# The first two output tiles of each down projection, block by block in turn

## The diff under test

The blocks of the first two output tiles take turns: first block of tile 0, first block of tile 1, second block of tile 0, second block of tile 1, and so on; the other six tiles keep their order. The same list, `DOWN_ORDER`, now gives the order to the loads, to ScalarE's rounding, to GpSimd's subtraction and to TensorE. ScalarE squares tile 0 after it has rounded blocks 3 to 7, and tile 1 after block 8.

```diff
--- before.py
+++ after.py
@@ -55,6 +55,7 @@
 
 
 DOWN_CUTS = [(0, 7), (7, 14), (14, 22)]
+DOWN_ORDER = [(m, b) for b in range(len(DOWN_CUTS)) for m in (0, 1)] + [(m, b) for m in range(2, DC) for b in range(len(DOWN_CUTS))]
 GU_BLOCKS = 2 * FT
 FFN_BLOCKS = GU_BLOCKS + len(DOWN_CUTS) * DC
 LAYER_BLOCKS = 2 * FFN_BLOCKS + NW + DC
@@ -467,7 +468,7 @@
             return in_block(l) + NW
 
         def down_block(l, f, m, b):
-            return ffn_block(l, f) + GU_BLOCKS + m * len(DOWN_CUTS) + b
+            return ffn_block(l, f) + GU_BLOCKS + DOWN_ORDER.index((m, b))
 
         def pair_count(n, i, c):
 
@@ -536,9 +537,9 @@
                         sp.wait_ge(sem(f"block_used{s}"), u + i)
                         sp.sem_inc(sem("slot_seen"), 1)
                         sp.dma_start(RAW[s][:], w_gu_v[q % 2][l, f, :, :, bass.ds((i * 2 + q // 2) * P, P)]).then_inc(sem(f"raw_loaded{s}"), 16)
-                for m in range(DC):
-                    for b, (r0, r1) in enumerate(DOWN_CUTS):
-                        load_block(down_block(l, f, m, b), w_dn_v[l, f, :, r0:r1, m * P:(m + 1) * P], r1 - r0)
+                for m, b in DOWN_ORDER:
+                    r0, r1 = DOWN_CUTS[b]
+                    load_block(down_block(l, f, m, b), w_dn_v[l, f, :, r0:r1, m * P:(m + 1) * P], r1 - r0)
 
             def load_x(i):
                 src = io["x_prompt"][0, i * P:(i + 1) * P, :] if i < PT else io["x_sample"].rearrange("b t n -> (b t) n")
@@ -682,9 +683,9 @@
                 with pool.Fori(WINO_FROM // 2, FT // 2 - 1) as i:
                     for c in (2, 3):
                         sums_low(n, i, c)
-                for m in range(DC):
-                    for b, (r0, r1) in enumerate(DOWN_CUTS):
-                        low(down_block(l, f, m, b), r1 - r0)
+                for m, b in DOWN_ORDER:
+                    r0, r1 = DOWN_CUTS[b]
+                    low(down_block(l, f, m, b), r1 - r0)
 
             for l in range(DEPTH):
                 cross(l * 3)
@@ -723,8 +724,8 @@
                 A(WHI[s][:, 0:n], RAW[s][:, 0:n], ACT.Copy).then_inc(sem(f"hi_ready{s}"), 1)
 
             def round_down(l, f, q):
-                if q < len(DOWN_CUTS) * DC:
-                    m, b = divmod(q, len(DOWN_CUTS))
+                if q < len(DOWN_ORDER):
+                    m, b = DOWN_ORDER[q]
                     r0, r1 = DOWN_CUTS[b]
                     round_weights(down_block(l, f, m, b), r1 - r0)
 
@@ -926,11 +927,11 @@
                         round_down(l, f, 2)
                     row_high(n, r)
                 for m in range(6):
-                    for b in range(3):
-                        round_down(l, f, m * 3 + 3 + b)
+                    for q in (range(3, 8), (8,))[m] if m < 2 else range(3 * m + 3, 3 * m + 6):
+                        round_down(l, f, q)
                     y_square(e, m)
-                for b in range(3):
-                    round_down(l, f, 21 + b)
+                for q in range(21, 24):
+                    round_down(l, f, q)
 
             act.wait_ge(sem("zeroed"), 1)
             for l in range(DEPTH):
@@ -2008,18 +2009,19 @@
                     for c in (1, 2):
                         summed_pair(n, i, c)
                 summed_pair(n, FT // 2 - 1, 1)
-                for m in range(DC - 2):
-                    pe.wait_ge(sem("up_scaled"), n * FT + FT - 1)
-                    if m >= 2:
+                pe.wait_ge(sem("up_scaled"), n * FT + FT - 1)
+                for m, b in DOWN_ORDER:
+                    if m >= DC - 2:
+                        break
+                    if m >= 2 and b == 0:
                         pe.wait_ge(sem("y_copied"), copies_before(e) + m - 1)
-                    for b, (r0, r1) in enumerate(DOWN_CUTS):
-                        blk = down_block(l, f, m, b)
-                        block_ready(blk)
-                        for r in range(r0, r1):
-                            if m == 0:
-                                pe.wait_ge(sem("hidden_split"), n * FT + r + 1)
-                            end = products(m % 2, blk % NSLOT, r - r0, hidden_row(r), r == 0, r == FT - 1)
-                        used(end, blk)
+                    blk, (r0, r1) = down_block(l, f, m, b), DOWN_CUTS[b]
+                    block_ready(blk)
+                    for r in range(r0, r1):
+                        if m == 0:
+                            pe.wait_ge(sem("hidden_split"), n * FT + r + 1)
+                        end = products(m % 2, blk % NSLOT, r - r0, hidden_row(r), r == 0, r == FT - 1)
+                    used(end, blk)
                 def part(m, b, g):
                     blk, (r0, r1) = down_block(l, f, m, b), DOWN_CUTS[b]
                     for r in range(r0, r1):
```

## The program it belongs to

```python
D_MODEL = 1024
D_FF = 256 * ((8 * D_MODEL // 3 + 255) // 256)      # 2816
def swiglu(x, w_gate, w_up, w_down):
    return (jax.nn.silu(x @ w_gate) * (x @ w_up)) @ w_down
...
x = x + 0.5 * rmsnorm(swiglu(h, prm['ffn_w_gate'][l, 0], prm['ffn_w_up'][l, 0],
                             prm['ffn_w_down'][l, 0]), g[1])
```

## Where the time went without the edit

| | |
|---|---|
| median of 3 runs (lowest to highest) | 2602.19 us (2598.74 to 2609.15) |
| the profiled execution: its own time, and its span | 2598.72 us, 2596.9 us |
| mean granted TensorE clock in it | 0.989 |
| TensorE matmuls busy | 2518.3 us (97%) |
| VectorE, GpSimd, ScalarE busy | 1531.5, 999.7, 945.5 us |
| DMA over the span | 73 GB/s |

### Profiler output for the unedited kernel

The page is one execution under the profiler, slowest core; times in us unless marked ns, Lnnn a source line. Parts: engine busy times, 40 slices in busy tenths (PEclk is TensorE's granted clock), DMA queues, the critical chain, the costliest instruction groups (busy, mean ns, idle before and its releaser), DMA issues.

```text
span 2596.9 us, 49728 instructions
## 1 busy us (share of the span) xinstructions
PE 2518.3 (97%) x20230; PEld 2454.4 (95%) x20230; DVE 1531.5 (59%) x2361; ACT 945.5 (36%) x1500; POOL 999.7 (38%) x584
## 2 busy tenths in 40 slices
PE   8999999999899999999999999999998999999998
PEld 8999999999789999999999999998987899999998
DVE  6767710876774777660277666028667657766503
ACT  5444411422523443441244344123144234444311
POOL 5454533432112445443344544335312043545331
PEclk9999999999999999999999999999999999999999
DMA  4322222323102223322222332222230022232221
GB/s 118 88 81 81 77 72 64 88 65 95 42 3 75 66 82 88 90 62 73 77 66 81 88 89 67 71 83 64 65 105 17 14 64 82 85 93 79 68 76 63
DMA packets 356072, 188.64 MB, mean 73 GB/s; under 512 B 16330, under 2 KB 354086, under 8 KB 355912
## 3 DMA queue, kind: packets, MB, share of 16 engines
q1 hardware_dynamic: 355668, 186.25, 24.7%
q10 hardware_dynamic: 244, 0.08, 0.0%
HBM read 179.50 MB, written 6.80 MB: 72 GB/s over the span
## 4 chain that ended last, share of the span: by engine, by line
PE 84%; DVE 10%; ACT 2%; DVEq 2%; issue 1%; ACTq 0%; SPq 0%; DMA 0%
PE ps L1847 13%; PE ps L1849 13%; PE ps L1848 12%; PE ps L1970 11%; PE ps L1969 11%; PE ps L1968 11%; PE ps L1893 4%; DVE hidden_lo L1346 3%; PE ps L1836 1%; DVE xT L1196 1%; DVE ps L1192 1%; PE ps L2394 1%; PE ps L2412 1%; PE ps L1866 1%; PE ps L2082 1%
## 5 line engine op out<-in xcount | busy, mean ns | idle before, releaser
L642 POOL TENSOR_TENSOR w_lo<-w_raw,w_hi 128x896 fp32r<-128x896 f32 (+1 forms) x186 | 443.2, 2386 | 981.3 <-ACT w_hi L723 980.1
L1847 PE MATMUL ps<-h_split,w_hi 128*128 128x384 f32 (+1 forms) x1536 | 487.8, 318 | 3.2 <-DVEq L1303 2.7
L1849 PE MATMUL ps<-h_split,w_lo 128*128 128x384 f32 (+1 forms) x1536 | 478.8, 312 | 0.0
L1848 PE MATMUL ps<-hidden_lo,w_hi 128*128 128x384 f32 (+1 forms) x1408 | 438.3, 311 | 0.0
L723 ACT ACTIVATE w_hi<-w_raw 128x896 fp32r<-128x896 f32 (+1 forms) x186 | 188.8, 1019 | 511.3 <-DMA w_raw<-in_ffn_w_down 323.8
L1848 PE MATMUL ps<-h_split,w_hi 128*128 128x256 f32 (+1 forms) x1152 | 354.1, 307 | 0.0
L1847 PEld LDWEIGHTS ps<-h_split,w_hi 128*128 128x128 f32 x1536 | 290.7, 189 | 9.7 <-issue 7.3
L1849 PEld LDWEIGHTS ps<-h_split,w_lo 128*128 128x128 f32 x1536 | 292.9, 191 | 0.0
L661 POOL TENSOR_TENSOR w_lo<-w_raw,w_hi 128x512 fp32r<-128x512 f32 x144 | 186.9, 1298 | 253.8 <-DVEq L1331 253.8
L1848 PEld LDWEIGHTS ps<-hidden_lo,w_hi 128*128 128x128 f32 x1408 | 269.4, 191 | 0.5
L1969 PE MATMUL ps<-h_split,w_hi 128*128 128x320 f32 x864 | 266.4, 308 | 0.0
(11 more groups left out here) (390 smaller groups left out, 5810.8 us busy)
## 6 DMA issues: line engine op xcount, KB each, us to landing
w_raw<-in_ffn_w_gate SPq DMA_DIRECT2D x88, 512.0 KB, 4.6
w_raw<-in_ffn_w_up SPq DMA_DIRECT2D x88, 512.0 KB, 3.8
w_raw<-in_ffn_w_down SPq DMA_DIRECT2D x64, 448.0 KB, 3.3
w_raw<-in_w_in SPq DMA_DIRECT2D x42, 512.0 KB, 3.8
w_raw<-in_ffn_w_down SPq DMA_DIRECT2D x32, 512.0 KB, 3.6
w_raw<-in_w_out SPq DMA_DIRECT2D x16, 512.0 KB, 3.5
token_rows<-in_x_prompt SPq DMA_DIRECT2D x4, 512.0 KB, 6.1
k_cache<-in_cache_sb_k SPq DMA_DIRECT2D x2, 1024.0 KB, 5.8
```

The costliest lines, as they stand in the source:

```text
L642: nc.gpsimd.tensor_tensor(WLO[s][:, 0:n], RAW[s][:, 0:n], WHI[s][:, 0:n].bitcast(F32), ALU.subtract).then_inc(sem(f"lo_ready{s}"), 1)
L1847: MM(out, hi, mov[0][:, cols], start=first, stop=False)
L1848: MM(out, hi, mov[1][:, cols], start=False, stop=False)
L1849: return MM(out, lo, mov[0][:, cols], start=False, stop=last)
```

## Timing with the edit

The edit saved 1.3% of the run time.

| | before | after |
|---|---|---|
| median (lowest to highest) | 2600.47 us (2594.14 to 2609.15) | 2569.86 us (2568.88 to 2573.3) |
| profiled execution: its own time, span | 2598.72, 2596.9 us | 2568.88, 2567.1 us |
| mean granted TensorE clock | 0.989 | 0.993 |

The kernel after takes 0.987 of the time before (95% interval 0.9853 to 0.9887). The work is the same: TensorE has 20230 matmuls and VectorE 2361 instructions in both.

A forecast was written before the change was run, and what follows sets the result against it. Where the change acts, TensorE was taken to be bound by VectorE's splitting of gated rows. Regaining 241 missing matmuls at 0.147 us, 35 us, gave 2602 - 35 = 2567 us, range 2559 to 2582 us.

The forecast's parts named there:

- The sum: At the four down projections' starts, 241 missing matmuls at 0.147 us each are 35 us, nearly all regained.
- The clock: In 28 us windows at down projection starts, TensorE also crawls after waits, at 0.82 to 0.88; without waits it should not.
- The margin: First stage: row 12 wanted at 317 us, row 16 at 326.8 us; rows 16 to 19 split by 325.3 us.
- The rival for slower: Third weight block late in every stage, each losing 12 us in place of 8.8 us: about 2615 us; chance 0.03.

## Afterwards

### Why the prediction was right, and where it was not

**The cause of the gain.** The prediction said that TensorE is bound by VectorE's splits there, and that other work ahead of them removes the wait. That is what happened. Before, TensorE worked through all 22 gated rows of the first output tile as VectorE split them (subtracted each row's high part to get its low part), and VectorE was slower: rows 12 to 15 took it 9.01 us, where TensorE needs 0.88 us for a row. With the first two tiles in turn, TensorE has 14 rows of the second tile's products to do that need no new split. Its waits for splits, 17.9 us in the profile before, are gone, and a down projection (a stage) takes 146.95 us instead of 155.5 to 156.2 us. That the splits as a whole became no faster can be seen in the first stage, where the last one ended at 329.0 us after the change and at 327.15 us before. The proof is the old order with the wait alone taken away (tile 0 used other rows' low parts, with all of VectorE's and GpSimd's work kept): it took 2570.68 us, the kernel after 2569.86 us.

**The sum was right.** The prediction counted 241 matmuls missing from 28 us windows at the four starts, at 0.147 us each, 35 us. The four down projections gained 35.7 us in the profiles, 8.5 to 9.2 us each, all windows now hold 191 matmuls, and the whole kernel gained 31 us (2600.47 to 2569.86 us, where 2567 us was forecast; ratio 0.987, 0.9853 to 0.9887). The down projections gave what was expected. Between the two profiles, 6 us went back in the unchanged code between the down projections, which differs by as much from kernel to kernel; the two stretches are longer in profiles where TensorE's clock was at 0.50 for longer in them (3.4 and 10.2 us before, 10.2 and 13.7 us after). The prediction had no term for that, and whether the clock makes the difference, and why it fell more often, isn't shown.

**The clock was read wrongly.** The prediction named the lower granted clock after the waits (0.82 to 0.88 over the windows) as a part of the trouble. The trace shows the dip, but it cost next to nothing of its own: with filling matmuls in the waits the clock was 1.00 and the kernel took 0.9993 of before (0.9982 to 1.0003); in two of the four down projections 0.6 us came back, in the other two nothing to speak of, about 1.1 us of the 35.7. Where TensorE waits for a split at nearly every row anyway, a slower row mostly turns waiting into working. The missing matmuls had almost wholly one cause, so the sum over them still came out right, whichever way they were named.

**The margin was read too generously.** The prediction said that rows 16 to 19 would be split by 325.3 us, from the trace before, and did not look at rows 20 and 21. (It had row 16 wanted at 326.8 us; 30 rows of 0.88 us after 300.2 us are 326.6 us, which changes nothing.) After the change row 19 was split at 327.1 us, and the six splits of rows 16 to 21 took 9.26 us instead of 7.52 us, since five GpSimd subtractions, not four, fell into the stretch of the splits. The fifth is that of the seventh block. ScalarE now rounds it as it lands, at 322.24 us, ahead of squaring tile 0. With the old order and no wait in tile 0, TensorE was as fast, but ScalarE rounded that block behind the square, at 329.52 us, and the six splits took 7.54 us. Row 21 was ready at 329.0 us and wanted 35 rows after 299.95 us, at 330.9 us: 1.9 us to spare, which the prediction had not worked out. When the two tiles took only one turn, so that TensorE had 7 rows of other work and not 14, the same fifth subtraction came beside the last splits, and a stage kept 4.35 us of the loss where 2 us were expected (2590.08 us in all).

**The rival for slower did not happen.** It was that the third weight block in order would come late in every stage; in the first it was ready at 311.43 us and wanted at 312.3 us. It held by 0.9 us, and no wait for weights is in the list at the start of the down projections.

**The cause behind the cause.** The splits are slow because GpSimd's subtraction of weights runs beside them. With four of these subtractions taken out of each stage (the low parts left at zero) a split of rows 12 to 21 took 826 ns in place of up to 2.8 us, and the kernel in the old order took 2575.52 us (0.9903 of before, 0.9886 to 0.9921). The Trainium skill, "SBUF — State Buffer", section "SBUF: two separate sides", says that VectorE and GpSimd share one pair of ports, that the instruction which starts first holds it for its whole length, and that a VectorE operation with two SBUF inputs contends for it with a GpSimd operation that reads SBUF. The trace agrees: split and subtraction each read two SBUF tensors, and a split beside a subtraction waits for its end and does not merely run slower. In the first stage before, the splits of rows 12 and 14 end at 313.30 and 316.89 us, 0.68 us after the subtractions, which end at 312.62 and 316.21 us:

```profile
309.64 2.98 POOL L642 TENSOR_TENSOR w_lo<-w_raw,w_hi 128x1024 fp32r<-128x1024 f32 x1 [9.03 <-ACT w_hi L723]
310.50 2.80 DVE L1346 TENSOR_TENSOR hidden_lo<-hidden,hidden_hi_more 128x640 fp32r<-128x640 f32 x1
313.61 2.60 POOL L642 TENSOR_TENSOR w_lo<-w_raw,w_hi 128x896 fp32r<-128x896 f32 x1 [0.99 <-ACT w_hi L723]
314.37 2.52 DVE L1346 TENSOR_TENSOR hidden_lo<-hidden,hidden_hi_more 128x640 fp32r<-128x640 f32 x1
```

So it is in all six profiles: each of the 136 splits that took over 0.9 us ended 0.67 to 0.70 us after the end of a GpSimd instruction, and all the others took 0.82 to 0.83 us.

### What to carry to other kernels

Where a consumer eats a producer's output as it is made, and a second product needs the same output, let the two take turns: the second use of each block is time for the producer to get ahead, at no extra work. How far ahead it must get is read from the producer's last piece, not from its first wait, and the new order may itself bring a competitor of the producer forward. A low clock and a long wait in the same windows need not be two losses: count the work that is missing against a full stretch of the same stage, and fill or remove one wait to see which counts.

### What the runs showed of the hardware that was not expected

TensorE's granted clock fell from 1.00 to 0.50 in the kernel before though no wait for a split was over 1.8 us. In the first stage it fell at 314.45 us, 1.1 us after a wait of 1.77 us, and stayed there for 10.24 us; in the second it fell during the third of three waits of 1.78, 1.57 and 1.42 us, and stayed for 6.82 us. Such waits do not always bring it down. When the two tiles took only one turn, the first wait was 1.75 or 1.76 us in all four stages; behind it the clock fell in the third stage alone, for 3.41 us, and stayed at 1.00 in the other three (in the first through a second wait of 1.49 us). What decides between them isn't shown. Windows of TensorE, the kernel before and then the one with one turn:

```profile
314.45:324.69 10.24, 8.80 (x32) 0.50 0.18 51
1143.89:1150.71 6.82, 5.59 (x19) 0.50 0.01 2
...
318.00:335.00 17.00, 13.68 (x88) 1.00 0.19 55
1598.72:1602.13 3.41, 3.00 (x12) 0.50 0.00 0
```

Instructions of GpSimd for which TensorE never waited there set the pace of the whole start of a down projection: 826 ns became 2165 ns in the mean for the splits of rows 12 to 15, and 7.7 us of each stage hung on it. A split beside one ended 0.67 to 0.70 us after it.
